# One stream of weights moved ahead of a block, one product laid beside another stream, and longer rows for three loads, in an eight-core layer kernel

## The chip, the cores and the metric

The program runs on the 8 cores of one Trainium2 chip (trn2), one launch, with no exchange between cores. The metric is the device time of the slowest core in microseconds. All operands are float32 in HBM.

## The reference

One transformer layer over 256 tokens of width 2048, with three mixers beside each other and a gated sum:

```
h  = RMSNorm(x)
qa, ka, va, qb, kb, vb, bg, cg, xc = split(h @ w_in)       # 9 parts of 2048 columns
A  = softmax(qa ka^T * d^-0.5 + rel_bias[clip(distance)])  @ va   # 16 heads, chunks of 64 tokens
B  = rms_head((softmax(q1 k1^T) - lam * softmax(q2 k2^T)) @ vb) * 0.8    # 8 heads
C  = bg * causal_conv3(cg * xc)
gates = sigmoid(h @ w_gate + b_gate)                        # g_A, g_B, g_C
x  = x + (g_A*A + g_B*B + g_C*C) @ w_o
x  = x + relu(RMSNorm(x) @ w1)^2 @ w2                       # width 8192 in between
```

The bias of A depends on the distance of query and key, clipped at 128, so that for the oldest 64 of the 256 keys in a chunk's window it is one value for each head.

## The kernel before, in words

A core takes one chunk of 64 query tokens with the 256 tokens (its window) that they can see, and half of the heads. Eight cores cover 4 chunks and 2 halves. Each core streams about 305 tiles of weights from HBM, 128 rows by 2048 columns of float32 (1 MiB) each, and uses each tile once.

**The ring.** `raw` has 8 slots (`RING`). SP, the queue that issues every DMA, walks `LOADS`, the order in which `weight_loads` lists the tiles. Before it issues tile n it waits until tile n-8 is used up (`wait_for_slot`). So TensorE (PE) may be at most 8 tiles behind SP, and these 8 are either landed and unused, or on their way.

**The order of the tiles.** Four pairs come (`PAIRS`): in each, 16 "own" tiles (a projection of the core's 64 tokens: queries of B, gate of B, queries of A, gate of A) alternate with 8 "keys" tiles (keys of B or A for the 256 tokens, rounded by ScalarE (ACT) into `w_hi`, with the rest by VectorE (DVE) in `w_lo`, `window_step`). After pair 1 stands the stream `c_g` (`BETWEEN`); after pair 3 stand the streams of `SOLO`: `x_c`, `g_c`, `v_b`, `b_g`, `v_a0`, `o0`, `v_a1`, `o1`, then the MLP's `up0` to `down3`. A stream has 16 tiles, or 8 where it is one of `HALF_LOADS` or `o0`, `o1`.

**Work of PE beside the streams.** `own_step` multiplies one tile (4 matmuls), `halo_step` adds 32 earlier tokens for `c_g` and `x_c`. For the values the kernel first forms the probabilities times h ("mixing", `mix_h`, 6 matmuls of 128x512), then multiplies the values' weights with that (`value_step`). The products `y_b`, `y_a0`, `y_a1` have 16 tiles each. `ROUNDS` and `MIX_H_AT` say beside which stream they stand: y_b beside `g_c`, y_a0 beside `b_g`, y_a1 beside `v_a0` and `o0`. The probabilities of A and B are turned by `turn_probs` (names pT_a, pT_b).

**Two side banks.** Every small product (a turned tile, a bias row, a tile of scores, a mixed tile) goes to one of two PSUM banks, in turn, by the list `SIDE`. PE waits until the bank's earlier content was read by ACT or DVE.

**Other names.** `acc_own` and `acc_win` are the accumulators. `wide` holds the relative bias `rel` for A (`load_rel`, 64 rows by 8 heads by 256 values twice), `x_own` a copy of the core's own tokens out of `x` (`copy_own_x`), and `x` the window. POOL adds the mask to `rel` and does the convolution (`convolve`).

Of the kernel before, what the change touches and what calls it, by code (L numbers as in the profile page):

```python
# [34 lines left out]
AFTER_PAIR, BETWEEN = 1, "c_g"  # L35
# [3 lines left out]
SOLO = ["x_c", "g_c", "v_b", "b_g", "v_a0", "o0", "v_a1", "o1", "up0", "up1", "down0", "up2", "down1", "up3",  # L39
# [14 lines left out]
def weight_loads(kt):  # L54

    order = []
    for i in range(PAIRS):
        for k2 in range(kt // 2):
            order += [("own", i, 2 * k2), ("keys", i, k2), ("own", i, 2 * k2 + 1)]
        for name in ([BETWEEN] if i == AFTER_PAIR else SOLO if i == PAIRS - 1 else []):  # L60
            order += [("solo", name, k) for k in range(loads_of(name, kt))]
    return order
# [8 lines left out]
def build_trunk(nc, t):  # L71
# [12 lines left out]
    EXT = t["rel_ext"].shape[1]  # L84
# [14 lines left out]
    ROUNDS = {"g_c": "y_b", "b_g": "y_a0", "v_a0": "y_a1", "o0": "y_a1"}  # L99
    BESIDE_V, BEFORE_O = 4, 8  # L100
    MIX_H_AT = {name: {k: [k - 1, k] for k in range(1, KT, 2)} for name in ("g_c", "b_g")}
# [4 lines left out]
    READS = ["g_c", "v_b", "b_g", "v_a0", "v_a1"]  # L106

    ctx = ExitStack()
    with ctx:
# [19 lines left out]
        spare = sb("spare", [P, D])  # L129
# [7 lines left out]
        x_own = sb("x_own", [P, HALF])  # L137
# [21 lines left out]
        ident, gains_norm, gains, pick, lam_cols, tap_cols = columns(first, [P, 2 * KT, 4, 2, 4, 3 * KT])  # L159
# [8 lines left out]
        rel = wide[:, 0:2, :].rearrange("p a (m k) -> p (a m) k", k=WINDOW)  # L168
# [6 lines left out]
        x1, hid = spare[:, 0:HALF], spare[:, HALF:D]  # L175
        squares = hid
# [7 lines left out]
        def mixed(k):  # L184
# [8 lines left out]
                  "b_g": acc_own[:, :], "v_a0": acc_win[:, 0, :], "o0": acc_win[:, 1, :], "v_a1": acc_own[:, :],  # L193
# [8 lines left out]
        x_in = [sem(f"x_in{i}") for i in range(4)]  # L202
# [8 lines left out]
        solo_read, halo_read = sem("solo_read"), sem("halo_read")  # L211
        side_full = [sem(f"side_full{i}") for i in range(2)]
# [23 lines left out]
        def units(name, n, first=0):  # L236
# [4 lines left out]
                + units("kT", 4, 4 * KEYS_B1) + units("scores_b", 4)  # L241
                + units("bias_a", 2) + units("kT", 4, 4 * KEYS_A0) + units("qT_a", 2)
                + units("pT_b", 2) + units("bias_c", 2) + units("kT", 4, 4 * KEYS_A1) + units("scores_a", 4)
                + units("y_b", KT) + units("uT", 2) + units("uhT", 1) + units("pT_a", 4) + units("convT", 2)
                + units("y_a0", KT)
# [56 lines left out]
        def _(sp):  # L302
# [17 lines left out]
            def copy_own_x():  # L320
                for i in range(4):
                    sp.wait_ge(x_in[i], 16)
                for h in range(2):
                    sp.dma_start(x_own[h * CHUNK:(h + 1) * CHUNK, :], x[CHUNK:P, NB - 1, h * HALF:(h + 1) * HALF]) \
                        .then_inc(x_own_in, 16)
# [10 lines left out]
            for i in range(4):  # L336
# [24 lines left out]
        def _(pe):  # L361
# [45 lines left out]
            def turn_x(i):  # L407
                if i % 2 == 0:
                    pe.wait_ge(x_in[i // 2], 16)
# [56 lines left out]
            def mix_h(name, k):  # L466
# [9 lines left out]
                heads = slice(first, first + 4)  # L476
                for b in range(NB):
# [937 lines left out]
```

## Time and profile before

| | us |
|---|---|
| median of 3 runs | 986.34 |
| lowest of them | 986.05 |
| the profiled execution's own time | 987.16 |
| span of its slowest core (core 5), first to last instruction | 985.6 |
| spans of all cores | 976.2 to 985.6 |

The trace is of core 5. Its span leaves 1.6 us of the execution's own time outside. The highest of the three runs, 1077.74 us, stands apart from the other two. Times in the rows are microseconds from the span's start. The granted clock is that of TensorE, 1.00 at 2.4 GHz, and 0.991 to 0.997 in the mean of each core.

### The profile page before, as it was taken

How to read it: one execution, taken by the hardware profiler on the slowest of the kernel's cores; microseconds unless marked ns; L12 is line 12 of the kernel's file. 1: busy time of each engine (PE TensorE's matmuls, PEld its weight loads, DVE VectorE, ACT ScalarE, POOL GpSimd, SP SyncE). 2: the span in 40 equal slices, each digit the busy share in tenths (PEclk: the TensorE clock that was granted, in tenths of full speed). 3: DMA queues.
4: the chain of work that ended last, by engine and by line, in shares of the span. 5: the costliest groups of instructions: out<-in, count | busy, mean ns of one | idle time of the engine just before them, and what ended most of it. 6: DMA issues, size and time to landing. Idle time of an engine off the chain costs nothing.

```text
span 985.6 us, 11089 instructions; the slowest of 8 cores (976.2 to 985.6 us)
## 1 busy us (share of the span) xinstructions
PE 838.0 (85%) x4300; PEld 410.5 (42%) x4300; DVE 156.4 (16%) x208; ACT 199.0 (20%) x444; POOL 33.3 (3%) x20
## 2 busy tenths in 40 slices
PE   3999998999999999999999999987666667665666
PEld 1656565434556565234555458462112122121121
DVE  2242321203332213112111112011000000000000
ACT  2241732422425523512121011000000000000000
POOL 0000100200000100100040000000000000000000
PEclk9999999999999999999999999999999999999999
DMA  8999999999999999889999999999999999999996
GB/s 270 335 318 339 339 290 346 342 342 326 339 341 340 335 332 330 280 277 322 343 342 337 334 343 332 338 342 336 341 339 341 341 330 346 340 339 337 345 338 214
DMA packets 46719, 323.96 MB, mean 329 GB/s; under 512 B 5062, under 2 KB 6214, under 8 KB 7884
## 3 DMA queue, kind: packets, MB, share of 16 engines
q1 hardware_dynamic: 46668, 323.25, 97.8%
q8 instruction: 36, 0.59, 0.2%
q14 instruction: 15, 0.12, 0.0%
HBM read 322.44 MB, written 0.26 MB: 327 GB/s over the span
## 4 chain that ended last, share of the span: by engine, by line
PE 48%; DMA 48%; SPq 2%; ACT 1%; issue 1%; DVE 0%; ACTq 0%; DVEq 0%
DMA raw<-weights_dram 48%; PE acc_own L366 16%; PE acc_win L366 6%; PE acc_win L494 4%; PE acc_win L391 4%; PE acc_win L392 3%; PE acc_win L393 3%; PE acc_win L380 3%; PE side L478 2%; PE side L479 2%; PE side L480 2%; PE side L404 1%; SPq L344 1%; PE side L452 1%; PE side L505 1%
## 5 line engine op out<-in xcount | busy, mean ns | idle before, releaser
L366 PE MATMUL acc_own<-raw,own_h 128*64 128x512 f32 x896 | 212.8, 610 | 14.8 <-DMA raw<-weights_dram 11.8
L366 PE MATMUL acc_win<-raw,kT 128*64 128x512 f32 x512 | 125.9, 609 | 65.7 <-DMA raw<-weights_dram 65.2
L366 PEld LDWEIGHTS acc_own<-raw,own_h 128*64 128x64 f32 x896 | 60.7, 138 | 131.8 <-issue 130.1
L961 DVE TENSOR_TENSOR w_lo<-raw,w_hi 128x1024 fp32r<-128x1024 f32 x64 | 77.9, 1225 | 220.4 <-ACT w_hi L703 207.5
L703 ACT ACTIVATE w_hi<-raw 128x1024 fp32r<-128x1024 f32 x64 | 67.0, 1055 | 191.3 <-DMA raw<-weights_dram 113.3
L391 PE MATMUL acc_win<-w_hi,hT_hi 128*128 128x512 f32 x256 | 103.5, 404 | 0.0
L392 PE MATMUL acc_win<-w_hi,hT_lo 128*128 128x512 f32 x256 | 100.0, 390 | 0.0
L393 PE MATMUL acc_win<-w_lo,hT_hi 128*128 128x512 f32 x256 | 99.9, 390 | 0.0
L366 PEld LDWEIGHTS acc_win<-raw,kT 128*64 128x64 f32 x512 | 36.5, 137 | 149.5 <-issue 149.5
L366 PE MATMUL acc_own<-raw,kT 128*64 128x512 f32 x256 | 62.0, 601 | 37.7 <-DMA raw<-weights_dram 37.7
L366 PE MATMUL acc_win<-raw,own_h 128*64 128x512 f32 x256 | 60.2, 610 | 6.7 <-DMA raw<-weights_dram 4.6
L391 PEld LDWEIGHTS acc_win<-w_hi,hT_hi 128*128 128x128 f32 x256 | 48.1, 188 | 35.9 <-issue 26.8
L393 PEld LDWEIGHTS acc_win<-w_lo,hT_hi 128*128 128x128 f32 x256 | 48.0, 188 | 10.4
L392 PEld LDWEIGHTS acc_win<-w_hi,hT_lo 128*128 128x128 f32 x256 | 48.2, 188 | 9.0
L366 PEld LDWEIGHTS acc_own<-raw,kT 128*64 128x64 f32 x256 | 18.3, 136 | 80.1 <-issue 80.1
L1261 DVE TENSOR_TENSOR kT<-acc_win,kT 128x512 f32<-128x512 f32 x1 | 0.7, 692 | 286.6 <-PE acc_win L366 286.6
L478 PE MATMUL side<-w_hi,hT_hi 128*128 128x512 f32 x96 | 40.0, 417 | 0.0
L479 PE MATMUL side<-w_hi,hT_lo 128*128 128x512 f32 x96 | 37.7, 392 | 0.0
L480 PE MATMUL side<-w_lo,hT_hi 128*128 128x512 f32 x96 | 37.4, 389 | 0.0
L366 PEld LDWEIGHTS acc_win<-raw,own_h 128*64 128x64 f32 x256 | 18.0, 139 | 42.3 <-issue 42.3
L380 PE MATMUL acc_win<-raw,own_h 128*32 128x512 f32 x256 | 30.8, 598 | 0.0
L478 PEld LDWEIGHTS side<-w_hi,hT_hi 128*128 128x128 f32 x96 | 18.0, 187 | 19.9 <-issue 16.7
(135 smaller groups left out, 497.3 us busy)
## 6 DMA issues: line engine op xcount, KB each, us to landing
raw<-weights_dram SPq DMA_DIRECT2D x303, 1024.0 KB, 21.1
x<-xw_dram SPq DMA_DIRECT2D x4, 512.0 KB, 9.1
wide<-rel_ext_dram SPq DMA_DIRECT2D x2, 512.0 KB, 21.1
raw<-weights_dram SPq DMA_DIRECT2D x2, 512.0 KB, 19.9
x_own<-x SPq DMA_DIRECT2D x2, 256.0 KB, 19.7
consts<-consts_dram SPq DMA_DIRECT2D x1, 384.0 KB, 22.8
out_dram<-kT SPq DMA_DIRECT2D x1, 256.0 KB, 2.6
first<-first_dram SPq DMA_DIRECT2D x1, 109.0 KB, 2.2
```

The lines of the kernel that those rows point to most:

```text
L344: sp.dma_start(slot, rows).then_inc(full, 16)
L366: done = nc.tensor.matmul(acc[h * CHUNK:(h + 1) * CHUNK, c * N:(c + 1) * N], stationary, moving[:, (h * cols + c) * N:(h * cols + c + 1) * N],
L380: done = nc.tensor.matmul(acc_halo[name][j * HALO:(j + 1) * HALO, :], own_h[:, k, 0:HALO], moving[:, j * N:(j + 1) * N], start=(k == 0), s ...
L391: nc.tensor.matmul(o, hT_hi[:, k, tokens], w_hi[:, r, cols], start=(k == 0), stop=False)
L392: nc.tensor.matmul(o, hT_lo[:, k, tokens], w_hi[:, r, cols], start=False, stop=False)
L393: done = nc.tensor.matmul(o, hT_hi[:, k, tokens], w_lo[:, r, cols], start=False, stop=(k == KT - 1))
L478: nc.tensor.matmul(o, h_hi[:, b, tile], pT_hi[:, heads, b, :], start=(b == 0), stop=False)
L479: nc.tensor.matmul(o, h_lo[:, b, tile], pT_hi[:, heads, b, :], start=False, stop=False)
L480: done = nc.tensor.matmul(o, h_hi[:, b, tile], pT_lo[:, heads, b, :], start=False, stop=(b == NB - 1))
L494: done = nc.tensor.matmul(acc[h * CHUNK:(h + 1) * CHUNK, m * width:(m + 1) * width], mixed(k)[:, (2 * m + h) * CHUNK:(2 * m + h + 1) * CHU ...
L703: nc.scalar.activation(w_hi[:, n % SPLIT, :], raw[:, slot_of("keys", i, k // 2), (k % 2) * HALF:(k % 2 + 1) * HALF], ACT.Copy).then_inc(sp ...
L961: nc.vector.tensor_tensor(w_lo[:, n % SPLIT, :], raw[:, slot_of("keys", i, k // 2), (k % 2) * HALF:(k % 2 + 1) * HALF], w_hi[:, n % SPLIT, ...
```

## The change

- **Long rows.** x is loaded as 2 DMAs of 128 rows of 8 KB in place of 4 DMAs with rows of 2 KB; `turn_x(0)` waits for both. The relative bias comes as a table made on the host, only for the 192 nearer keys: 128 rows of 6 KB in one DMA, in place of 1024 rows of 1 KB in two. The far 64 keys get a column value (`far_bias`). `x_own` isn't copied out of `x` in pair 0 but loaded from HBM into `u`, after the fifth tile of `v_a0`, as 128 rows of 4 KB.
- **Order.** `b_g`'s 16 tiles stand right behind `c_g`'s, ahead of pair 2. The turning of B's second keys and B's scores move from `c_g` to `b_g`, the turning of B's probabilities from `x_c` to pair 2 (into `spare`, a buffer of its own). b_g's product is read out by DVE into `bg` when its stream ends, and POOL multiplies it into g_C.
- **Mixing.** y_a0 stands beside `v_b`. A's probabilities are turned at steps 10 and 12 of `g_c`, in place of steps 4 to 7 of `v_b`.

```diff
-AFTER_PAIR, BETWEEN = 1, "c_g"
+AFTER_PAIR, BETWEEN = 1, ("c_g", "b_g")
-SOLO = ["x_c", "g_c", "v_b", "b_g", "v_a0", "o0", "v_a1", "o1", "up0", "up1", "down0", "up2", "down1", "up3",
+SOLO = ["x_c", "g_c", "v_b", "v_a0", "o0", "v_a1", "o1", "up0", "up1", "down0", "up2", "down1", "up3",
-    ROUNDS = {"g_c": "y_b", "b_g": "y_a0", "v_a0": "y_a1", "o0": "y_a1"}
+    ROUNDS = {"g_c": "y_b", "v_b": "y_a0", "v_a0": "y_a1", "o0": "y_a1"}
...
-                for h in range(2):
-                    sp.dma_start(rel[h * CHUNK:(h + 1) * CHUNK, :, :],
-                                 bass.AP(t["rel_ext"].tensor, h * MH * EXT + CHUNK + 1,
-                                         [[1, CHUNK], [EXT, MH], [1, WINDOW]])).then_inc(rel_in, 16)
+                sp.dma_start(rel_flat[:, 0:MH * NEAR], t["rel_near"]).then_inc(rel_in, 16)
...
-            for i in range(4):
-                cols = slice(i * N, (i + 1) * N)
-                sp.dma_start(x[:, :, cols], xw[:, :, cols]).then_inc(x_in[i], 16)
+            for b in range(NB):
+                sp.dma_start(x[:, b, :], xw[:, b, :]).then_inc(x_in[b], 16)
...
-                    copy_own_x()
+                elif at == ("solo", "v_a0", 4):
+                    load_own_x()
...
-                if name == BETWEEN:
-                    if 8 <= k < 12:
-                        turn_keys(KEYS_B1, k - 8)
-                    elif k >= 12:
-                        scores("b", k - 12)
+                if name == "b_g":
+                    if k < 4:
+                        turn_keys(KEYS_B1, k)
+                    elif 6 <= k < 10:
+                        scores("b", k - 6)
                 elif name == "x_c":
-                    if k == 0:
-                        for i in range(2):
-                            turn_probs("b", i)
-                    elif k in (3, 5):
+                    if k in (3, 5):
...
+                elif name == "g_c":
+                    if k in (10, 12):
+                        for i in range(2):
+                            turn_probs("a", k - 10 + i)
...
+            def b_gate_out():
+                dve.wait_ge(*stream_done("b_g"))
+                nc.vector.tensor_scalar(bg[:, :], acc_of["b_g"], r_own[:, 0:1], None, MUL).then_inc(bg_read, 1)
...
+            pool.wait_ge(gate_done, 3)
+            pool.wait_ge(bg_read, 1)
+            nc.gpsimd.tensor_tensor(gC[:, :], gC[:, :], bg[:, :], MUL).then_inc(gates_c, 1)
```

On PE, at the start of the stream `v_b`, before. A row is the source line, the instruction, what it writes and reads, and the shape; a number after x is a repeat. L404 is a turned tile, L494 a `value_step`:

```order
L404 MATMUL side<-first,u 128x128 [waits own_read,side_read1]
L404 MATMUL side<-first,u 128x128 x3
L494 MATMUL acc_win<-raw,x 64x256 [waits win_read_dve,halo_read,raw_full0,side_read1]
L494 MATMUL acc_win<-raw,x 64x256 x7
L404 MATMUL side<-first,u 128x128 [waits side_read0]
L404 MATMUL side<-first,u 128x128 x3
L494 MATMUL acc_win<-raw,x 64x256 [waits raw_full1,side_read0]
L494 MATMUL acc_win<-raw,x 64x256 x7
L404 MATMUL side<-first,uh 128x128 [waits halo_read,side_read1]
```

The same place in the changed kernel, from the second turned tile on (L411 is now the turned tile, L503 the `value_step`, L487 to L489 the mixing):

```order
L411 MATMUL side<-first,u 128x128 [waits side_read0]
L411 MATMUL side<-first,u 128x128 x3
L503 MATMUL acc_win<-raw,x 64x256 [waits raw_full1,side_read0]
L503 MATMUL acc_win<-raw,x 64x256 x7
L487 MATMUL side<-w_hi,hT_hi 128x512 [waits side_read1,side_read0,h_split_lo]
L488 MATMUL side<-w_hi,hT_lo 128x512
L489 MATMUL side<-w_lo,hT_hi 128x512
L487 MATMUL side<-w_hi,hT_hi 128x512
L488 MATMUL side<-w_hi,hT_lo 128x512
L489 MATMUL side<-w_lo,hT_hi 128x512
L487 MATMUL side<-w_hi,hT_hi 128x512 [waits side_read0]
```

Twelve matmuls of mixing, two tiles of y_a0, now stand behind every second step of `v_b`, each with a wait for a side bank.

On DVE, between pair 1 and pair 2, before (L1046 is `row_max` of B's scores, L961 the rest of rounded key weights, L1050 to L1062 the reciprocals and the difference of B's probabilities):

```order
L1046 TENSOR_REDUCE neg_max<-s 128x8 [waits side_read1,side_read0]
L961 TENSOR_TENSOR w_lo<-raw,w_hi 128x1024 [waits split_hi,win_done] x7
L1050 RECIPROCAL r_sum_b<-row_sum 128x8 [waits exp_done]
L1058 SCALAR_TENSOR_TENSOR lam_ratio<-row_sum,neg_lam,r_sum_b 128x4 [waits rsum_done,lam_diff]
L1062 SCALAR_TENSOR_TENSOR s<-s,lam_ratio 128x256 [waits ratio_done]
```

And in the changed kernel:

```order
L1063 TENSOR_REDUCE neg_max<-s 128x8 [waits side_read1,side_read0]
L1067 RECIPROCAL r_sum_b<-row_sum 128x8 [waits exp_done]
L1075 SCALAR_TENSOR_TENSOR lam_ratio<-row_sum,neg_lam,r_sum_b 128x4 [waits rsum_done,lam_diff]
L1079 SCALAR_TENSOR_TENSOR s<-s,lam_ratio 128x256 [waits ratio_done]
L1079 SCALAR_TENSOR_TENSOR s<-s,lam_ratio 128x256 x3
L1088 TENSOR_TENSOR gB<-gB,consts 128x1024 [waits prep_done,gate_done]
L1146 TENSOR_SCALAR bg<-acc_win,r_own 128x1024 [waits own_done]
L976 TENSOR_TENSOR w_lo<-raw,w_hi 128x1024 [waits split_hi,win_done] x4
```

All of B's softmax, and the read of b_g's accumulator, now stand ahead of pair 2's first rounded weights.

## Rows read from the trace of the kernel before

**Rows 1.** The page, 40 equal slices of 24.6 us each.

```profile
PE   3999998999999999999999999987666667665666
DMA  8999999999999999889999999999999999999996
GB/s 270 335 318 339 339 290 346 342 342 326 339 341 340 335 332 330 280 277 322 343 342 337 334 343 332 338 342 336 341 339 341 341 330 346 340 339 337 345 338 214
DMA packets 46719, 323.96 MB, mean 329 GB/s; under 512 B 5062, under 2 KB 6214, under 8 KB 7884
```

**Rows 2.** Stretches of core 5: busy time, PEclk, DMA share, GB/s.

```profile
2.00:12.00 10.00, 1.94 (x8) 1.57 (x8) 0.00 (x0) 2.05 (x4) 0.00 (x0) 1.00 0.90 227
12.00:42.00 30.00, 24.39 (x100) 13.54 (x100) 10.93 (x21) 8.70 (x15) 0.00 (x0) 1.00 1.01 338
58.00:72.00 14.00, 13.86 (x65) 8.23 (x63) 4.27 (x11) 5.82 (x8) 0.00 (x0) 1.00 1.01 311
134.00:148.00 14.00, 14.00 (x67) 8.73 (x64) 2.45 (x2) 3.27 (x4) 0.00 (x0) 1.00 1.03 252
235.00:305.00 70.00, 68.91 (x297) 40.03 (x298) 22.39 (x23) 25.39 (x37) 0.00 (x0) 1.00 1.00 336
311.20:389.90 78.70, 78.70 (x348) 47.63 (x349) 21.16 (x20) 32.44 (x88) 4.54 (x2) 1.00 1.00 333
390.90:446.50 55.60, 53.71 (x311) 16.55 (x312) 12.51 (x15) 20.93 (x62) 2.90 (x1) 0.97 0.89 285
446.50:498.70 52.20, 52.20 (x226) 26.04 (x227) 7.40 (x10) 10.69 (x25) 0.00 (x0) 1.00 1.00 335
588.70:609.30 20.60, 20.44 (x281) 18.22 (x280) 4.67 (x5) 1.38 (x2) 0.00 (x0) 1.00 1.01 328
609.30:643.00 33.70, 32.66 (x149) 18.40 (x148) 5.73 (x11) 4.73 (x7) 0.00 (x0) 1.00 1.00 342
700.00:950.00 250.00, 161.80 (x674) 48.93 (x672) 0.00 (x0) 9.23 (x12) 0.00 (x0) 0.99 1.00 340
```

**Rows 3.** L344's weight loads, issue to landing: issued in 390:446, in 700:950.

```profile
DMA to landing us min/median/max: 7.5/9.0/10.9
DMA to landing us min/median/max: 20.8/22.8/24.1
```

**Rows 4.** The page, DMA issues: out, in, count, KB each, us to landing.

```profile
raw<-weights_dram SPq DMA_DIRECT2D x303, 1024.0 KB, 21.1
x<-xw_dram SPq DMA_DIRECT2D x4, 512.0 KB, 9.1
wide<-rel_ext_dram SPq DMA_DIRECT2D x2, 512.0 KB, 21.1
x_own<-x SPq DMA_DIRECT2D x2, 256.0 KB, 19.7
```

**Rows 5.** SP's timeline behind the bias load: start, us.

```profile
125.57 9.05 SPq L344 DMA_DIRECT2D raw<-weights_dram  x1
```

**Rows 6.** PE's timeline, the waits of four places; in brackets the idle time.

```profile
284.28 1.94 PE L366 MATMUL acc_own<-raw,own_h 128*64 128x512 f32 x8 [0.18 <-DMA raw<-weights_dram]
...
411.56 0.63 PE L404 MATMUL side<-first,keys 128*128 128x128 f32 x4 [1.89 <-ACT keys L775]
...
535.04 1.94 PE L366 MATMUL acc_own<-raw,own_h 128*64 128x512 f32 x8 [1.81 <-DMA raw<-weights_dram]
...
656.58 1.97 PE L494 MATMUL acc_own<-raw,kT 128*64 128x128 f32 x32 [0.89 <-DMA raw<-weights_dram]
```

**Rows 7.** Pieces of the chain that ended last: start, us, what.

```profile
504.48 3.60 PE acc_win L494 x32
508.08 0.59 PE side L404 x4
...
546.58 0.43 PE side L478
...
549.56 3.58 PE acc_own L366 x16
```

More of the change, by code:

```diff
@@ L97, in build_trunk @@
     TURNED = turned_tiles(KT)
-    ROUNDS = {"g_c": "y_b", "b_g": "y_a0", "v_a0": "y_a1", "o0": "y_a1"}
+    ROUNDS = {"g_c": "y_b", "v_b": "y_a0", "v_a0": "y_a1", "o0": "y_a1"}
     BESIDE_V, BEFORE_O = 4, 8
-    MIX_H_AT = {name: {k: [k - 1, k] for k in range(1, KT, 2)} for name in ("g_c", "b_g")}
+    MIX_H_AT = {name: {k: [k - 1, k] for k in range(1, KT, 2)} for name in ("g_c", "v_b")}
     MIX_H_AT["v_a0"] = {5 + 2 * j: [j, j + 1] for j in range(0, BESIDE_V, 2)}
@@ L104, in build_trunk @@
     VALUES = {"v_b": "y_b", "v_a0": "y_a0", "v_a1": "y_a1"}
-    READS = ["g_c", "v_b", "b_g", "v_a0", "v_a1"]
+    READS = ["g_c", "v_b", "v_a0", "v_a1"]
     ctx = ExitStack()
@@ L192, in build_trunk @@
         acc_of = {"c_g": acc_own[:, :], "x_c": acc_own[:, :], "g_c": acc_win[:, 0, :], "v_b": acc_win[:, 1, :],
-                  "b_g": acc_own[:, :], "v_a0": acc_win[:, 0, :], "o0": acc_win[:, 1, :], "v_a1": acc_own[:, :],
+                  "b_g": acc_win[:, 1, :], "v_a0": acc_win[:, 0, :], "o0": acc_win[:, 1, :], "v_a1": acc_own[:, :],
                   "o1": acc_win[:, 1, :]}
@@ L201, in build_trunk @@
         last_full = sem("last_full")
-        x_in = [sem(f"x_in{i}") for i in range(4)]
+        x_in = [sem(f"x_in{b}") for b in range(NB)]
         first_in, consts_in = sem("first_in"), sem("consts_in")
@@ L407, in turn_x @@
             def turn_x(i):
-                if i % 2 == 0:
-                    pe.wait_ge(x_in[i // 2], 16)
+                if i == 0:
+                    for b in range(NB):
+                        pe.wait_ge(x_in[b], 16)
                 turn("xT", i, [x[:, b, k * P:(k + 1) * P] for k in (2 * i, 2 * i + 1) for b in range(NB)])
@@ L556, in solo_side @@
                         scores("a", k - 12)
+                elif name == "g_c":
+                    if k in (10, 12):
+                        for i in range(2):
+                            turn_probs("a", k - 10 + i)
                 elif name == "v_b":
@@ L592, in wait_for_accumulator @@
             def wait_for_accumulator(name):
-                before_it = {"v_a0": "g_c", "o0": "v_b", "v_a1": "b_g", "up0": "v_a0", "up1": "v_a1"}
+                before_it = {"v_a0": "g_c", "o0": "v_b", "up0": "v_a0", "up1": "v_a1"}
                 if name == "c_g":
@@ L716, in x_squares @@
             def x_squares(b):
-                if b == 0:
-                    for i in range(4):
-                        act.wait_ge(x_in[i], 16)
-                else:
+                act.wait_ge(x_in[b], 16)
+                if b > 0:
                     act.wait_ge(ssx_done, 1)
@@ L836, in gate, with halo_turned_out @@
                 nc.scalar.activation(dst[:, :], dst[:, :], ACT.Sigmoid).then_inc(gate_done, 1)
+            def halo_turned_out():
+                act.wait_ge(*full_of("uhT", 0))
+                rows = bank_of("uhT", 0).rearrange("p (q j r) -> p j q r", q=4, j=4)
+                for h in range(2):
+                    done = nc.scalar.activation(uT[:, :, h, 0:2].rearrange("p (j q) c -> p j q c", j=2),
+                                                rows[:, 2 * h:2 * h + 2, :, HALO - 2:HALO], ACT.Copy)
+                done.then_inc(read_of("uhT", 0)[0], 1)
             def square_sums_b():
@@ L890, in _ @@
                     normalise_keys(KEYS_B1)
+                    c_gate_out()
                     for j in range(4):
                         keys_out(KEYS_B1, j)
-                    c_gate_out()
+                    gate("g_b", gB)
+                    exponentials("b")
                     for n in range((i + 1) * KT, (i + 1) * KT + SPLIT):
                         round_weights(n)
-            for i in range(2):
-                probs_high("pT_b", i)
             key_squares(KEYS_A1)
@@ L911, in _ @@
             for k in range(0, KT, 2):
+                if k in (10, 12):
+                    for i in range(2):
+                        probs_high("pT_a", k - 10 + i)
                 mixed_out("y_b", k)
@@ L1224, in _ @@
             mix_b()
-            for k in range(1, KT, 2):
-                mixed_out("y_a0", k)
             mix_c()
```

159 lines of the change are left out of this document (90 added, 69 removed).

## Prediction

> **What bounds the kernel now.** I read the slices of the page first. The DMA engines are busy at nine tenths or more in 36 of 40 slices and move about 340 GB/s; the low slices are the first (270), the sixth (290) and slices 17 and 18 (280, 277) [rows 1]. 324 MB at 340 GB/s are 953 us of 985.6, so the kernel is bound by its loads, and what can be won stands in those few slices: about 30 us, with the start and the end of the program in it. A change of 2%, 19.7 us, is about what a measurement of this kernel tells from no change.
>
> Then I read single stretches. In the undisturbed ones a 1 MiB tile takes 1.0486/0.336 = 3.12 us (235:305) [rows 2]. At 134:148 the engines are busy all the time but move only 252 GB/s: the bias with its 1 KB rows. SP itself sits 9.05 us in the issue behind it [rows 5]. At 390.9:446.5 it is another thing: the DMA share is 0.89 and the rate 285, while PE is busy 53.7 of 55.6 us [rows 2]. There PE is late and the ring runs dry: a tile lands 9.0 us after its issue, where it needs 22.8 when seven others are ahead of it [rows 3]. So the buffer between PE and the loads is worth some 13 us, and once it is used up, PE's time is the kernel's time, until PE waits for loads again. PE catches up at three places that matter here: 284.28, just before pair 3; 535.04, at the end of `v_b` and the beginning of `b_g`; 656.58, the last tile of `v_a1` [rows 6]. Behind 656.58 the loads alone decide, and nothing of the change lies there but one load that moves.
>
> **The change part by part, long rows.** x: in 2:12 the rate is 227 against 338 just behind it [rows 2], so 10 x (1 - 227/338) = 3.3 us at most; part of that is the first load's own latency. I take 2.5, with 0 and 3.3 as bounds. `turn_x(0)` now waits for all of x; PE's first work comes a little later, and the first weights arrive later than that anyway. Own x out of pair 0: 58:72 lost 14 x (1 - 311/338) = 1.1 us, and its 0.52 MB [rows 4] took 1.6: 2.7 us. Bias: 134:148 lost 14 x (1 - 252/338) = 3.6 us, and 1.05 MB become 0.79, another 0.8: 4.4 us. Together 9.6 us; if only bytes counted, it would be 0 + 1.6 + 0.8 = 2.4. All of it lies ahead of pair 3, where the loads pace PE, so it moves pair 3's start.
>
> The Trainium skill ("DMA: Bandwidth & Descriptors", "Why small descriptors are slow (HBM only)") lets a packet cost about 3 cycles beside its 32-byte beats, and exempts copies within SBUF. By that, 1 KB rows would lose only 3 in 35 and the sum of the three would be near 3 us; the 252 GB/s of the bias stretch speaks against it, and the measured row decides for me. The rival that this gives is worked out below from bytes alone.
>
> **The order.** b_g's 16 tiles, 16 x 3.12 = 49.9 us of loads, move ahead of pair 2. Beside them PE has 8 pairs of steps at 3.58 [rows 7] and eight small products, some 35 us in all by my estimate, and `c_g` loses its side work. So PE, which comes late out of pair 1, has 15 us to catch up within `b_g` and waits for loads in what is left of them. That changes no time: the loads run on. The clock should stay: the MLP's stretch has PE busy 161.8 of 250 us at a granted clock of 0.99 [rows 2]. B's softmax on ACT and DVE has the six steps behind the scores at step 9, 6 x 3.12 = 18.7 us, to itself, and the read into `bg` is one instruction of 1024 columns, covered by pair 2's first tiles, which come 3.12 us apart. Turning B's probabilities in pair 2 (0.9 us of PE) is covered, because PE waits for loads there (284.28) [rows 6]. Were that cover gone, it would cost its 0.9.
>
> The price stands later. Before, the 49.9 us of b_g's loads stood beside 28.6 us of its own steps and 24 of mixing, behind `v_b`, where PE had just caught up. Now the mixing stays in the block behind pair 3 and the loads are gone from it. From pair 3's start to the end of `o0` PE never catches up, and its time counts in full:
> - start of pair 3: 311.2 + 49.9 - 9.6 = 351.5
> - pair 3, unchanged: 78.7 [rows 2]
> - `x_c`: 55.6 [rows 2]. The 1.0 us of turning ahead of it is gone. The wait of 1.89 for the normalised keys [rows 6] stays: ACT gets to them only after the bias that PE makes at step 5.
> - `g_c`: 52.2 [rows 2] and four turned tiles at 0.59 [rows 7] = 54.6
> - `v_b`: 16 steps at 1.80 (3.60 for two), five turned tiles at 0.59, and 16 mixed tiles at 1.49 (549.56 - 546.58 for two) [rows 7]: 28.8 + 3.0 + 23.8, with 0.5 for the gate's sigmoid, which ACT has ahead of the first turned tile: 56.1
> - `v_a0` and `o0` with y_a1's mixing: 20.6 and 33.7, unchanged [rows 2]
>
> The sum is 650.8 for the end of `o0`, where it was 643.0: 7.8 us later. Over `x_c` to `o0` PE needs 220.6 us for 64 tiles that take 199.7 to load. The last tile of `o0` is used up 3.0 us before that end, at 647.8; its slot is refilled by the last tile of `v_a1`, which lands 7.5 to 9.0 us later [rows 3]: 655.8. Before, PE waited for that tile until 656.58 [rows 6]. From there both kernels have the same 104 tiles of loads. So the end moves by -0.7 us. Own x's new load (1.6 us of engine time) falls into the stretch where PE, not the loads, sets the pace, so I cost it at nothing; issued where the queue is full it would cost 1.6.
>
> POOL's product g_C times b_g follows the convolution, where POOL has nothing else to do, and DVE needs it only when `v_b` is at step 13. I cost it at nothing; if DVE had to wait for it, the two banks of step 12 and 13 would stay full and PE with them, which is a case of the last rival below.
>
> So 987.16 - 0.7 = 986.5 for the profiled execution; that lies 0.8 above the median of the runs, so 985.6 against the median. I say 985.5: 9.6 us are won at the front and given back behind pair 3.
>
> **The rivals.** *The loads keep the pace.* If PE's block were shorter than its rows say, the front's 9.6 us would be kept, and so would the loss at 390.9:446.5, 55.6 x (1 - 285/338) = 8.7, less own x's 1.6: 987.2 - 16.7 = 970.5, 970 against the median. For it: the loads bound the rest. Against it: PE would have to save 21 us over `x_c` to `o0`, and `g_c` shows it busy for 52.20 of 52.20 us. 0.08.
>
> *Long rows give only their bytes.* Then pair 3 starts 7.2 us later, and PE's block with it: 985.5 + 7.2 = 992.7. For it: the slices around the sixth are no higher than 340 in the mean, but a core that loads less for a while may leave its share to others and get it back, which a single slice can't tell. Against it: the engines are at 1.03 in 134:148 and at 1.01 in 58:72, so what they lose there they lose by their own work. 0.10.
>
> *The side banks become the wait; the other side.* In `v_b` each mixed tile needs a bank that ACT or DVE must have emptied, and ACT has the gate's sigmoid, the turned tiles, the halo and, in `g_c`, A's probabilities between them. PE is the kernel's time there, so each wait goes straight to the end. Mixing with 3.58 us between its pairs shows no wait in `g_c` (52.20 busy). In the changed `v_b` it is likewise 3.6 us apart. If each of the 8 pairs waited 1 us, the end would be 993.5; if five places had a wait like that of `x_c`, 1.89 us and a slower piece behind it (some 3.5 in all), 985.5 + 17.5 = 1003. It turns slower by 2% only from 20 us of such waits on. 0.16, nearly all of it below 1003.
>
> **How the numbers follow.** The forecast, 985.5 with its own range of 980 to 990 (x at 0 or 3.3, the refill at 7.5 or 9.0, `v_b` within 3 us), has 0.66. The range that holds 8 in 10 goes from 978, into the gap to the first rival, to 995, which takes in the second and the mild form of the third. Faster by 2% would be under 966.6, below even the first rival: 0.02. Slower by 2% is over 1006: 0.03. Within: 0.95.
>
> **What would show it.** In the changed profile: no slice near 290 in the sixth place; pair 3 starting near 351; the DMA rate under 320 not for 50 us but, on and off, from about 430 to 655; PE without a wait for loads in that block, and the issue-to-landing time near 9 us in it; PE waiting for loads again in `v_a1`. The forecast is wrong if pair 3 starts much later than 351 (long rows), if PE waits for loads inside `g_c` or `v_b` (first rival), or if `v_b` takes over 58 us (third).

## The result and the profile after

| | before | after |
|---|---|---|
| median, us (18 runs each) | 987.6 | 989.94 |
| ratio of undisturbed runs | 1 | 1.0028, 95% interval 1.0015 to 1.004 |
| own time of the profiled execution | 987.16 | 987.79 |
| span of its slowest core (core 5 in both) | 985.6 | 986.2 |
| mean span of the eight cores | 981.2 | 983.0 |

The change costs 0.28%, some 2.8 us, which is within 2% and yet clearly not a gain. The forecast was a gain of 0.8 us. The time lies inside the range (978 to 995), but it moved the other way. In many executions some cores show a lower granted clock and end 10 us and more later, whatever the kernel: the ratio leaves these executions out, and "undisturbed" in the experiments means the cores with a granted clock above 0.984.

The page of the changed kernel, 40 slices of 24.7 us, to be read against [rows 1]:

```profile
PE   3999999998689999999999999998877787666566
PEclk9999999999999999999999999997878888999999
DMA  8999999999999999998999899999999999999996
GB/s 271 339 341 338 331 341 342 336 338 337 342 337 341 338 341 337 339 320 289 314 342 314 293 305 332 321 313 343 338 342 338 343 342 333 345 342 344 328 342 219
DMA packets 45007, 323.70 MB, mean 328 GB/s; under 512 B 5014, under 2 KB 5142, under 8 KB 5916
```

The sixth slice is at 341, where it was 290: the slow stretch of the bias is gone. PE has a gap in slices 10 to 12, `b_g`. And the two low slices of before (280, 277) have become a trough of nine, from 320 down to 289 and on to 313, slices 18 to 27 but one.

Stretches of core 5: busy time, PEclk, DMA share, GB/s. Each answers to one in [rows 2]; the five in the middle are pair 3, `x_c`, `g_c`, `v_b` and `v_a0`, to within 2 us:

```profile
2.00:12.00 10.00, 0.00 (x0) 0.00 (x0) 0.00 (x0) 0.00 (x0) 0.00 (x0) 1.00 0.94 245
58.00:72.00 14.00, 14.00 (x66) 8.36 (x66) 6.63 (x14) 7.47 (x10) 0.71 (x1) 1.00 0.99 339
134.00:148.00 14.00, 14.00 (x66) 9.60 (x65) 2.45 (x2) 4.32 (x6) 0.00 (x0) 1.00 1.00 341
351.00:429.00 78.00, 78.00 (x346) 46.66 (x345) 22.34 (x20) 33.86 (x90) 4.54 (x2) 1.00 1.00 337
429.00:485.00 56.00, 54.11 (x319) 17.70 (x317) 12.41 (x21) 20.62 (x59) 2.90 (x1) 1.00 0.91 302
485.00:540.00 55.00, 53.86 (x241) 27.32 (x238) 10.52 (x15) 12.80 (x29) 0.00 (x0) 1.00 0.97 328
540.00:596.00 56.00, 55.66 (x375) 37.56 (x375) 8.49 (x11) 9.51 (x16) 12.79 (x6) 1.00 0.92 295
596.00:616.50 20.50, 20.50 (x282) 18.27 (x281) 6.35 (x13) 3.08 (x10) 1.02 (x1) 1.00 1.00 351
660.00:840.00 180.00, 141.56 (x566) 44.74 (x564) 5.76 (x12) 6.37 (x9) 0.66 (x1) 0.81 1.00 339
```

In 134:148 it is 341 GB/s against 252, in 58:72 339 against 311, in 2:12 245 against 227. In the block PE is busy all but 1.9 us of `x_c`, 1.1 of `g_c` and 0.3 of `v_b`, and it is the loads that pause. The time from issue to landing of the weight loads (now L350) says the same over the whole block; issued in 430:655 and in 700:950:

```profile
DMA to landing us min/median/max: 5.5/8.9/12.5
DMA to landing us min/median/max: 21.3/22.6/23.9
```

Before, the median in 430:655 was 16.5, and 9.0 only in `x_c` [rows 3]. PE's timeline on core 5 (start, us, what, in brackets the idle time and what ended it) at the borders of the sum and at PE's waits:

```profile
277.98 3.37 PE L373 MATMUL acc_own<-raw,own_h 128*64 128x512 f32 x8 [4.03 <-DMA raw<-weights_dram]
...
352.56 1.94 PE L373 MATMUL acc_own<-raw,own_h 128*64 128x512 f32 x8
...
452.05 0.63 PE L411 MATMUL side<-first,keys 128*128 128x128 f32 x4 [1.89 <-ACT keys L787]
...
519.03 0.63 PE L411 MATMUL side<-first,s 128*128 128x128 f32 x4 [0.57 <-DVE kT L1040]
...
540.72 0.60 PE L411 MATMUL side<-first,u 128*128 128x128 f32 x4
...
546.00 0.47 PE L487 MATMUL side<-w_hi,hT_hi 128*128 128x512 f32 x1 [0.34 <-ACT uT L807]
...
596.38 1.86 PE L503 MATMUL acc_win<-raw,x 128*64 128x128 f32 x30
...
656.96 7.16 PE L503 MATMUL acc_own<-raw,kT 128*64 128x128 f32 x128
...
700.12 2.33 PE L373 MATMUL acc_win<-raw,kT 128*64 128x512 f32 x8 [0.40 <-DMA raw<-weights_dram]
```

Between 277.98 and 700.12 PE waits for no load that cost it 0.3 us or more. Before, it caught up at 284 (by 0.18 us), at 535 and at 656 [rows 6]. What PE waited for from 60 us to pair 3, with total, number of times and longest: the kernel before (60:311), then the changed kernel (60:351), both core 5:

```profile
PE acc_own L366 <- DMA raw<-weights_dram: 4.5, 4, 3.1
PE acc_own L366 <- ACT u L743: 1.5, 1, 1.5
PE acc_own L366 <- ACT q L739: 0.5, 1, 0.5
```

```profile
PE acc_win L373 <- DMA raw<-weights_dram: 10.5, 11, 1.5
PE acc_own L373 <- DMA raw<-weights_dram: 7.6, 5, 4.0
```

All 18.1 us of the second lie between 206 and 278: in the end of `c_g`, in `b_g` and at pair 2's first own tiles. In the timeline above, the last row but one is the second half of `v_a1`: four tiles without a pause, where PE before stood still for each of the last two.

### The profile page after: what moved, and what is told of

Read it like the earlier page. It is cut to its first block, busy times and chain, and to the rows that moved or that the text cites. A ratio compares the mean times of both kernels' runs of the same rounds, so it can differ in the third digit from the quotient of the medians.

```text
span 986.2 us, 11093 instructions; the slowest of 8 cores (980.4 to 986.2 us)
## 1 busy us (share of the span) xinstructions
PE 855.5 (87%) x4300; PEld 414.4 (42%) x4300; DVE 157.8 (16%) x216; ACT 199.4 (20%) x444; POOL 34.8 (4%) x22
## 4 chain that ended last, share of the span: by engine, by line
PE 60%; DMA 37%; ACT 1%; issue 1%; DVE 1%; SPq 0%; DVEq 0%; ACTq 0%
DMA raw<-weights_dram 36%; PE acc_own L373 16%; PE acc_win L373 9%; PE acc_win L398 6%; PE acc_win L399 6%; PE acc_win L400 6%; PE acc_win L503 4%; PE side L487 3%; PE acc_win L387 2%; PE side L488 2%; PE side L489 2%; PE side L411 2%; PE acc_own L503 1%; DMA x<-xw_dram 1%; PE side L514 1%
## 5 line engine op out<-in xcount | busy, mean ns | idle before, releaser
L373 PE MATMUL acc_own<-raw,own_h 128*64 128x512 f32 x768 | 180.9, 607 | 8.3 <-DMA raw<-weights_dram 8.2
L373 PE MATMUL acc_win<-raw,kT 128*64 128x512 f32 x512 | 137.8, 662 | 51.7 <-DMA raw<-weights_dram 51.2
L373 PE MATMUL acc_win<-raw,own_h 128*64 128x512 f32 x384 | 92.2, 618 | 12.4 <-DMA raw<-weights_dram 10.5
L373 PEld LDWEIGHTS acc_own<-raw,own_h 128*64 128x64 f32 x768 | 51.3, 138 | 112.8 <-issue 112.2
L373 PE MATMUL acc_own<-raw,kT 128*64 128x512 f32 x256 | 68.3, 655 | 31.6 <-DMA raw<-weights_dram 31.6
L373 PEld LDWEIGHTS acc_win<-raw,own_h 128*64 128x64 f32 x384 | 27.6, 140 | 65.3 <-issue 65.3
L487 PE MATMUL side<-w_hi,hT_hi 128*128 128x512 f32 x64 | 26.6, 415 | 0.3 <-ACT uT L807 0.3
L488 PE MATMUL side<-w_hi,hT_lo 128*128 128x512 f32 x64 | 25.1, 392 | 0.0
L959 ACT ACTIVATE wide<-acc_win,r 128x1024 f32<-128x1024 f32 x2 | 2.2, 1114 | 113.0 <-PE acc_win L373 113.0
L489 PE MATMUL side<-w_lo,hT_hi 128*128 128x512 f32 x64 | 24.9, 390 | 0.0
```

What stands on the lines that cost most here:

```text
L373: done = nc.tensor.matmul(acc[h * CHUNK:(h + 1) * CHUNK, c * N:(c + 1) * N], stationary, moving[:, (h * cols + c) * N:(h * cols + c + 1) * N],
L487: nc.tensor.matmul(o, h_hi[:, b, tile], p_hi_T[:, heads, b, :], start=(b == 0), stop=False)
L488: nc.tensor.matmul(o, h_lo[:, b, tile], p_hi_T[:, heads, b, :], start=False, stop=False)
L489: done = nc.tensor.matmul(o, h_hi[:, b, tile], p_lo_T[:, heads, b, :], start=False, stop=(b == NB - 1))
```

## Experiments

Beside the ratio of a whole chip, where there is one, the table gives the mean span of the undisturbed cores, against the same of the kernel before on the same chip. Where a kernel ran on several chips, the values stand in the order of the runs.

| kernel | undisturbed cores, us against before (before = 976.6 to 987.7) | ratio of the chip |
|---|---|---|
| changed kernel, again | +2.8, +2.5, +4.3 | 0.9996 [0.9958, 1.0034]; 0.9999 [0.9973, 1.0025]; 1.0028 [1.0000, 1.0056] |
| long rows alone, old order | -3.7, -4.2, -4.2 | |
| b_g behind pair 3, the rest changed | -10.1, -8.5, -10.3 | 0.9863 [0.9838, 0.9889] |
| bias of `x_c` two steps earlier | +1.9, +1.0 | 0.9960 [0.9914, 1.0006] |
| lighter y_a0 | -2.4 | |
| short x and short bias rows | +5.6 | |
| own x copied too | +4.6 | 1.0027 [1.0003, 1.005] |
| bias from the old source | +6.1 | 1.0056 [1.0039, 1.0072] |
| bias rows of 768 B, odd addresses | +5.9 | 1.0054 [1.0038, 1.007] |
| bias rows of 768 B, round addresses | +5.8 | 1.0039 [1.0017, 1.0062] |
| short rows of x | +5.4 | 1.0039 [1.0016, 1.0063] |

A difference here is good to 1.0 to 1.4 us, that of the lighter y_a0 to 1.8 (95% intervals over the executions). The changed kernel by itself is +2.5 to +4.3, which agrees with the first comparison; its three ratios leave room for no change at all.

**The front alone.** The kernel before with the long rows and the late load of own x, streams in the old order (cut here and below to the lines that carry the edit; the rest makes the near and far bias fit):

```diff
-                for h in range(2):
-                    sp.dma_start(rel[h * CHUNK:(h + 1) * CHUNK, :, :], bass.AP(t["rel_ext"].tensor, ...
+                sp.dma_start(rel_flat[:, 0:MH * NEAR], t["rel_near"]).then_inc(rel_in, 16)
...
-            for i in range(4):
-                sp.dma_start(x[:, :, cols], xw[:, :, cols]).then_inc(x_in[i], 16)
+            for b in range(NB):
+                sp.dma_start(x[:, b, :], xw[:, b, :]).then_inc(x_in[b], 16)
...
-                    copy_own_x()
+                elif at == ("solo", "v_a0", 4):
+                    load_own_x()
```

> The kernel before with the long rows alone: x in 2 loads of 8 KB rows, the near bias in one load of 6 KB rows, own x from HBM behind the fifth tile of v_a0; the order of streams and the mixing as before. My theory (the front is won, and PE's block behind pair 3 gives it back only because of the new order): PE's block keeps its length and starts 8.9 us earlier, as the landings of the changed kernel show, less 1.6 us for own x's load, so about -7 us against the kernel before, -10 against the changed one. Rival 1 (long rows give only their bytes): -1 to -2 us. Rival 2 (the end is set by something behind the block, such as the lower clock in the MLP's streams, whatever the front does): 0.

> The long rows alone, again, on another chip if there is one. The first time the four cores of the undisturbed die won 4 us where I expected 7: with faster loads PE no longer catches up before pair 3 (78.7 + 51 + 76.3 us of PE's time for pair 1, c_g and pair 2 against 64 tiles of 3.12), so it comes later into its block. By that: -4 to -5 us against the kernel before, and PE without a wait for loads between pair 1 and pair 3. Rival (own x's load in v_a0 costs the rest): PE waits for loads in pair 2 as before.

> The kernel before with only its long rows and the late load of own x, in the old order: -4 us against the kernel before, as twice so far, 0.996 as a ratio. My prediction's sum of the front (9.6 us), less what TensorE's block after pair 3 takes of it, would say -7.

Measured: -3.7, -4.2 and -4.2 us. The first expectation was nearly twice too high; the second, -4 to -5 with a PE that never waits for loads between pair 1 and pair 3, was met. All that PE waited for in 60:303 in the third run (core 7):

```profile
PE acc_own L364 <- ACT u L740: 1.5, 1, 1.5
```

No core of the three traces waits there for a load. The page of the third run, GB/s by slices:

```profile
GB/s 274 341 340 343 335 343 343 332 341 345 344 328 346 345 332 302 291 317 331 346 342 339 337 328 347 340 343 340 338 345 343 335 342 341 343 339 343 340 345 173
```

The sixth slice is whole, and behind pair 3 there is still the old trough (302, 291, 317). So the front has a worth of some 4 us with the old order, and the same chip says what the order adds to it: from 972.7 (long rows alone) to 981.2 (the changed kernel), +8.5 us. By the sum in the prediction it was 9.6 less 0.7, 8.9.

**b_g back behind pair 3.** All of the change but the place of `b_g` and of the small products around it: B's second keys and scores go back beside `c_g`; g_C's bias rows, A's second keys and A's scores stand beside `b_g`; A's probabilities are turned in `x_c`; y_a0 stays beside `v_b`. The lines that move the stream:

```diff
-AFTER_PAIR, BETWEEN = 1, ("c_g", "b_g")
+AFTER_PAIR, BETWEEN = 1, ("c_g",)
-SOLO = ["x_c", "g_c", "v_b", ...
+SOLO = ["b_g", "x_c", "g_c", "v_b", ...
```

> The changed kernel with b_g's stream behind pair 3 in place of behind c_g: the side work of c_g as in the kernel before, B's probabilities turned at steps 10 and 11 of pair 2, g_C's bias, A's second keys and A's scores beside b_g, A's probabilities turned beside x_c, y_a0 beside v_b as in the change. PE then has b_g's 21 us of slack where it is latest. My theory (PE's sum of work against its loads, with a buffer of some 13 us, decides): PE comes late out of pair 3, catches up in b_g and x_c, and its excess over g_c, v_b, v_a0 and o0 (3 + 6 + 5 us) stays within the buffer: the front's 9 us are kept and the loss at x_c shrinks, -8 to -12 us against the kernel before. Rival (it is the mixing beside v_b that costs, wherever b_g stands): 0 to +3 us, with the rate of the loads down in v_b.

> The kernel with b_g's stream back behind pair 3 a second time, to have it beside the kernels before and after on another chip or in another state. If the first run told the truth, the undisturbed cores end 10 us before those of the kernel before and 13 us before those of the changed kernel, within 1.5 us.

> The kernel with b_g's stream back behind pair 3, a third time, for a ratio of the whole chip. In the two comparisons so far its undisturbed cores ended 10.0 and 8.5 us before those of the kernel before: the ratio should be 0.990 to 0.992, and 11 to 13 us under the changed kernel.

Measured: -10.1, -8.5 and -10.3 us against the kernel before, -12.9, -11.0 and -14.6 against the changed one; the ratio for the chip is 0.9863. That ratio rests on two undisturbed executions of the chip (970.55 and 970.17 us); it is a gain over both kernels, and less than 2% over the one before. PE does the same work as in the changed kernel, and the mixing stands beside the same stream, so the rival, that the mixing beside `v_b` costs wherever `b_g` stands (0 to +3 us), is out. The moved small products can't be the reason either: PE waits for ACT twice in this kernel around them, 1.52 and 1.77 us, where the changed kernel has the one wait of 1.89. The page of the third run (core 7), GB/s by slices, and the last two waits of over 0.3 us for a load ahead of the mixing of y_a0:

```profile
GB/s 281 340 340 341 337 341 342 335 343 343 341 328 345 343 327 321 326 344 344 338 334 348 345 305 347 346 344 340 337 346 342 337 339 346 338 342 342 342 341 206
```

```profile
440.87 1.94 PE L372 MATMUL acc_own<-raw,own_h 128*64 128x512 f32 x8 [0.59 <-DMA raw<-weights_dram]
...
472.03 1.94 PE L372 MATMUL acc_win<-raw,own_h 128*64 128x512 f32 x8 [0.68 <-DMA raw<-weights_dram]
```

In place of the trough of nine there are four slices under 330, three of them at 321 to 327 and one at 305. The stretch of `v_b`'s landings, 515:563, and the issue-to-landing time of loads issued in 464:513:

```profile
515.00:563.00 48.00, 47.66 (x306) 31.02 (x305) 6.45 (x8) 8.57 (x14) 12.79 (x6) 1.00 1.00 345
```

```profile
DMA to landing us min/median/max: 18.7/21.3/23.7
```

PE enters `v_b` with the ring full (21.3 us from issue to landing against 8.9), and the loads run at 345 GB/s in the stretch in which `v_b`'s tiles land, where in the changed kernel they run at 295 beside it. The slack of `b_g`, some 15 us by the sum, is taken here by a PE that is late: it waits for no load between 200 and 345 us on any core. In the changed kernel the slack is spent in waits (15.1 to 18.3 us on the eight cores from 200 to 278, PE's gap in slices 10 to 12) and lost.

**PE's own matmuls in the block.** If PE is the bound there, fewer matmuls must show at the end:

```diff
-                    nc.tensor.matmul(o, h_lo[:, b, tile], p_hi_T[:, heads, b, :], start=False, stop=False)
+                    if name != "y_a0":
+                        nc.tensor.matmul(o, h_lo[:, b, tile], p_hi_T[:, heads, b, :], start=False, stop=False)
```

> The changed kernel without the low part of h in the mixing of y_a0: 4 matmuls for each of the 16 tiles in place of 6, so that part of the computation is left out. PE does 32 matmuls of 0.23 us fewer beside v_b, 7.4 us. My theory: -6 to -7.4 us against the changed kernel, -4 against the kernel before. Rival 2 (loads or the end decide): 0. Rival 4 (beside v_b it is the emptying of the two side banks by ACT and DVE that paces PE, not its own matmuls): under -3 us, and PE shows waits for ACT and DVE there.

Measured: -2.4 us against the kernel before. The changed kernel stands at +2.5 to +4.3 on other chips, so this is 5 to 7 us under it, where the theory with PE as the bound had said 6 to 7.4 and the two rivals 0 and under 3. And a wait for ACT inside the block:

```diff
-                    if k in (3, 5):
-                        bias("c", k // 2 - 1)
+                    if k in (1, 3):
+                        bias("c", k // 2)
```

> The changed kernel with the two bias products of g_C at steps 1 and 3 of x_c in place of 3 and 5, so that ACT normalises the keys before PE wants to turn them. My theory (from pair 3 to the end of o0 PE's time is the kernel's time): the wait of 1.89 us and the slow piece behind it go, -3 to -3.5 us against the changed kernel, about 0 against the kernel before. Rival 2 (loads or the end decide): 0 against the changed kernel. Rival 3 (the wait only moves to another place in the block): -1 or less.

> The changed kernel with g_C's two bias products at steps 1 and 3 of x_c, again, beside the changed kernel. Theory (PE's time is the kernel's from pair 3 to o0): -3 to -3.5 us against the changed kernel. Rival (loads or the end decide): 0.

Measured: +1.9 and +1.0, or, beside the changed kernel on the second chip (+2.8), -1.8 us, not the 3 to 3.5 expected: PE's wait of 1.89 us for the normalised keys is worth about itself.

**What made the bias slow.** The prediction took the row's length. One kernel undid x and the bias together, three changed the bias alone at one length of row, one x alone, and one added the copy within SBUF:

```diff
 # short x and short bias rows; rows at round addresses (this line alone)
+                sp.dma_start(rel_near, t["rel_near"][:, :, 0:NEAR]).then_inc(rel_in, 16)
 # odd addresses: table rows of 257 values, read from the second value on
+                sp.dma_start(rel_near, t["rel_near"][:, :, 1:NEAR + 1]).then_inc(rel_in, 16)
 # old source: one table of 24 KB, a piece shifted by one value for each token
+                                 bass.AP(t["rel_ext"].tensor, h * MH * EXT + CHUNK + 1,
+                                         [[1, CHUNK], [EXT, MH], [1, NEAR]])).then_inc(rel_in, 16)
```

> The changed kernel with x back in 4 loads of 2 KB rows and the near bias in rows of 768 B; own x stays where the change put it, and so do order and mixing. My theory: the block's start moves later by what these rows cost, 3 to 5 us, and the end with it: +3 to +5 us against the changed kernel, +6 to +8 against the kernel before. Rival 1 (only bytes count): 0 against the changed kernel, for the bytes are the same.

> The changed kernel with only the relative bias back at the kernel before's source: 2 DMAs that read, for each token, a piece shifted by one element of a table of 24 KB (16 heads by 384 values), 1024 rows in all, here of 768 B (only the 192 nearer keys). If it is this source that slows the DMA engines, whatever the row's length, the core moves clearly less than 320 GB/s for some 14 us around 134:148, as the kernel before did (252), and the undisturbed cores end 1.5 to 3.5 us later than those of the changed kernel. If the row's length alone cost it, this kernel and the two with rows of a table of their own, of the same length, all lose alike.

> The changed kernel with the near bias as 1024 rows of 768 B from a table of its own (1 MB), in which each row starts 4 bytes behind a multiple of 1028 bytes, so that rows neither overlap nor start at round addresses. If it is the start address that costs the engines time, around 134:148 the rate is under 320 GB/s; if it is that all rows come out of one small region of 24 KB, or overlap, the rate stays at 335 to 345 here. The end moves by 0 to +2 us.

> The changed kernel with the near bias as 1024 rows of 768 B from a table of its own, each row starting at a multiple of 1024 bytes, x in long rows. My prediction took the length of the rows as the cause of the slow stretch: then some 1.5 to 3 us are lost here around 134:148 and at the end. The trace of the kernel that had these rows and the short x together showed 337 GB/s there, which says that nothing is lost: the rate stays at 335 to 345 and the end moves by less than 1 us.

> The changed kernel with x loaded again as 4 DMAs with rows of 2 KB, nothing else. My prediction gave the long rows of x 2.5 us; the first own tile's landing in the traces (16.0 before, 15.6 after, mean of the cores) says 0.4. By the first the end moves by +2.5 us against the changed kernel, by the second by less than 1 us.

Core 5 in 120:150, the old source, then odd and then round addresses (columns as above, the rate last):

```profile
120.00:150.00 30.00, 30.00 (x141) 18.82 (x140) 6.35 (x7) 11.87 (x26) 0.82 (x1) 1.00 1.00 315
```

```profile
120.00:150.00 30.00, 30.00 (x142) 18.82 (x140) 6.93 (x9) 12.80 (x24) 0.00 (x0) 1.00 1.00 333
```

```profile
120.00:150.00 30.00, 30.00 (x137) 18.36 (x137) 7.10 (x8) 13.87 (x27) 1.64 (x1) 1.00 0.99 340
```

All three load 1024 rows of 768 B. The rows at round addresses lose nothing; odd addresses lose 30 x (1 - 333/340) = 0.6 us; the old source 30 x (1 - 315/340) = 2.2 us. Core 5 is again only one core: in the mean of the eight the three rates are 323, 333 and 338, between the 304 of the kernel before and the 342 of the changed one with its rows of 6 KB. Against 342 the losses are 1.7, 0.8 and 0.4 us. So the length of the row was not the main cause. The small source, in which rows overlap, is the larger part of what was found; by the same mean the kernel before lost 3.3 us, and the rest of it goes with its longer rows with the 64 far keys, which no run here separates. At the end none of the four can be told from the others (+5.4 to +6.1). The changed kernel was +4.3 on the same chip in another set of runs, so each may cost 1 to 2 us there, good to about 1.6: less than the 4.4 of the sum, while the 2.5 for x lies at the edge.

> The changed kernel with one thing added: in pair 0, behind the gate biases, the own tokens are copied out of x within SBUF as 2 DMAs of 64 rows of 4 KB, as the kernel before does, here into a buffer that nothing reads; the late load stays. It prices the copy. By my sum's row (14 us at 311 GB/s in place of 338, and 0.52 MB) the end moves by +2.7 us against the changed kernel; if a copy within SBUF cost no more than its bytes, +1.6; the trace of the changed kernel, whose landings came 4 us nearer over this stretch, says +4. The loads pace TensorE there, and pair 3 starts later by the same amount.

```diff
+                for h in range(2):
+                    sp.dma_start(bg[h * CHUNK:(h + 1) * CHUNK, :], x[CHUNK:P, NB - 1, h * HALF:(h + 1) * HALF]) \
```

Measured +2.1 us against the changed kernel on the same chip (4.6 less 2.5). The stretch 58:72 on core 1, the changed kernel on that chip and then with the copy:

```profile
58.00:72.00 14.00, 14.00 (x67) 8.25 (x67) 6.94 (x15) 7.13 (x10) 1.40 (x1) 1.00 0.99 332
```

```profile
58.00:72.00 14.00, 12.75 (x58) 8.26 (x58) 4.10 (x10) 4.75 (x7) 0.00 (x0) 1.00 1.03 309
```

In the mean of the eight cores it is 333 and 323, a loss of 14 x (1 - 323/333) = 0.4 us; the prediction's 1.1 was read on core 5, whose 311 is the lowest rate of the eight before (mean 321). 2.1 lies between the 1.6 us of bytes alone and the 2.7 of my sum, and with 1.6 us of uncertainty it decides between them as little as against the trace's 4.

**The changed kernel again**, as the partner of these on their chips:

> The changed kernel once more, beside the others on one chip, so that they can be compared core by core. Every theory: +2 to +4 us against the kernel before.

> The changed kernel unaltered, so that the two others of this call have it on their own chip: +3.3 us against the kernel before on an undisturbed die, as in the first two comparisons, within 1.5 us.

> The changed kernel unaltered beside the two others: 1.003 of the kernel before, as in three comparisons. If it comes out at 1.004 to 1.006 instead, as the four kernels with one load back did on another chip, then those four loads cost nothing at the end, each.

## Why the prediction was wrong

**The block behind pair 3 came out as summed.** On core 5:

| | forecast | measured |
|---|---|---|
| pair 3 starts | 351.5 | 352.6 |
| `v_b` starts | 540.4 | 540.7 |
| `v_a0` starts | 596.5 | 596.4 |
| `o0` ends | 650.8 | 649.9 |
| last tile of `v_a1` lands | 655.8 | 656.8 |

Some of this agreement is luck: from pair 3's start to the end of `o0` PE took 297.4 us, not 299.3, and the last tile of `v_a1` landed 9.7 us after its issue on this core (8.4 in the mean of the cores), not 8. Pair 3's start is 352.56 against 311.19, that is 49.9 later by b_g and 8.5 earlier by the front (8.1 in the mean of the eight cores, 8.9 by their landings; 9.6 forecast). The loads did not keep the pace (the first rival), and the side banks cost 2 x 0.57 and 0.34 us in `g_c` and `v_b` (the third rival: 8 or 17.5). That PE's matmuls are the time there is shown by the lighter y_a0, and that it is the missing slack of `b_g` by the kernel with `b_g` behind pair 3.

**The step that failed is the front's term:** "Together 9.6 us ... All of it lies ahead of pair 3, where the loads pace PE, so it moves pair 3's start." The sum set 9.6 us won against 8.9 given back, so its sign hung on the 9.6. On one chip the long rows alone move the end by -4.2 us (-3.7 and -4.2 on two others), and order and mixing add +8.5, as summed. So it is -4.2 + 8.5 = +4.3 there, in place of -9.6 + 8.9 = -0.7. The waits show a reason: the loads pace PE ahead of pair 3 only here and there. In 60:311 they kept it waiting 4.5 us on core 5, and 2.9 in the mean of the eight cores; the wait of 0.18 us at 284.28, which the prediction read as PE catching up, is found on two of the eight cores only. With the long rows in the old order PE waits for no load there at all: it sets the pace itself, and what the loads win beyond that does not reach pair 3.

**The balance was also taken on one core.** "Before, PE waited for that tile until 656.58 ... So the end moves by -0.7 us." 656.58 is core 5, and core 5 was the latest of the eight. The same wait in the trace of before on cores 1, 2, 3 and 6:

```profile
655.88 1.97 PE L494 MATMUL acc_own<-raw,kT 128*64 128x128 f32 x32 [1.76 <-DMA raw<-weights_dram]
```

```profile
651.03 1.97 PE L494 MATMUL acc_own<-raw,kT 128*64 128x128 f32 x32 [0.95 <-DMA raw<-weights_dram]
```

```profile
653.65 1.97 PE L494 MATMUL acc_own<-raw,kT 128*64 128x128 f32 x32 [1.47 <-DMA raw<-weights_dram]
```

```profile
649.21 1.97 PE L494 MATMUL acc_own<-raw,kT 128*64 128x128 f32 x32 [1.02 <-DMA raw<-weights_dram]
```

Cores 0, 4, 5 and 7 are at 654.28, 654.98, 656.58 and 653.38, so the mean is 653.6. The sum starts from core 5 too: its pair 3 begins at 311.19, where the cores lie between 305.55 and 311.97, with a mean of 309.6. So core 5 was later than the mean by 3.0 us at the wait, but only by 1.6 at pair 3's start. With the mean at both ends the forecast's own sum gives 655.8 - 1.6 - 653.6 = +0.6, not -0.7, and with the front at 8.1 in place of 9.6 it gives +2.1. Measured in the two profiled executions: the mean landing of that tile moved by 1.8 (653.4 to 655.2) and the mean span by 1.8. On core 5 alone the front's 8.5 turns -0.7 into +0.4, and the span moved by 0.6.

**Another statement missed:** that PE waits for loads again in `v_a1`. It does so only at 700.12 (689.9 in a later profile, core 1, with the clock at full speed). The loads run at 313 GB/s in slice 27 and are back at 343 in slice 28, from 666 us, while PE is still late. In the mean of the cores the last tile of `v_a1` lands 1.8 us later than before, the last of `up0` 2.2, and the end is 1.8 later, so PE's being late in `o1` and `up0` cost little.

**The front's terms one by one.** x gave 0.4 us at the first tile's landing (16.0 to 15.6 in the mean of the cores). In the changed kernel with short rows of x PE is 2.5 us later at the end of pair 1 (178.3 against 175.8), which is the size that was forecast, but only 0.1 at pair 2's first key tile (279.7 against 279.6): the waits ahead of pair 2 take it up. At the end it was 1.1. Own x measured 2.1 against 2.7. The bias's 4.4 rested on the wrong cause and measured 1.8 for the source. "Long rows give only their bytes", the second rival, is near for the bias as far as the length goes, and not for the source.

**The Trainium skill** ("DMA: Bandwidth & Descriptors", "Why small descriptors are slow (HBM only)") charges a few cycles for each packet on top of its bytes, and the prediction set the 252 GB/s of the bias stretch against it. The rows of 768 B at round addresses, 340 GB/s in 120:150 on core 5 and 338 against 342 in the mean of the cores, side with the page on length: 1024 of them lose some 0.4 us. On its exemption of copies within SBUF the copy of own x says nothing, since its rows of 4 KB are not short.

**What stays open:** how the two traces of the sum compare with the experiments, which ran on other chips. The kernel before ends at 981.2 in the mean of the cores of its profiled execution, at 976.6 to 977.9 on three chips of the experiments and at 987.7 on a fourth. The changed kernel goes with it: 984.6 in the mean over the undisturbed executions of the first comparison (983.0 in the profiled one), 980.7 and 981.2 on two of the three chips, 990.2 on the fourth. So chips differ by more than the change, and a trace from one should not be set against a trace from another: by that the long rows alone would be worth 7.9 us at the end (981.2 less 973.3) and 7.0 to 7.6 at PE's start of pair 3, the 7 that was expected, and against the kernel before on the same chip they are worth 3.7 to 4.2. The kernel before has no trace on those chips, so which of its waits are shorter there is not known. Own x's late load was costed at nothing, and that was not tried by itself.

## What to carry to other kernels

Slack is worth something only at a place where the engine that needs it is already late: a load-heavy stream moved to where TensorE keeps up is waited out, and the same stream ahead of the compute-heavy block fills the ring for it (11 to 15 us between the two places here, on three chips). A saving ahead of that place counts only as far as the engine really waited there, so add up its waits before pricing one. When a sum of one engine's time is compared with a wait in a trace, take both ends of the sum on all cores, since the one core that the profile shows is the one that came late. And before a slow DMA stretch is put down to the length of its rows, look at what the rows are read from.

## What the runs showed of the hardware

- **The clock.** In the first profile of the changed kernel the granted clock is 1.00 up to 660, after some 380 us (278 to 656) of PE busy nearly without a pause. It is 0.66 in 665:675, then holds 0.81, which is neither of the levels 1.2 and 2.4 GHz (0.50 and 1.00), but for a short dip, until it is back at 1.00 from 840 on:

```profile
665.00:675.00 10.00, 7.37 (x24) 2.89 (x26) 1.26 (x4) 0.60 (x1) 0.00 (x0) 0.66 1.00 344
680.00:835.00 155.00, 121.51 (x434) 35.30 (x432) 3.94 (x7) 5.77 (x8) 0.66 (x1) 0.81 1.00 339
840.00:950.00 110.00, 71.30 (x304) 21.58 (x300) 0.00 (x0) 4.62 (x6) 0.00 (x0) 1.00 1.00 339
```

  In a later profile of the same kernel, core 1, the stretch 660:840 reads:

```profile
660.00:840.00 180.00, 121.57 (x616) 43.22 (x612) 5.76 (x12) 6.37 (x9) 0.66 (x1) 1.00 1.00 341
```

  "The clock should stay" held there and not in the first. It cost nothing that can be seen: the loads run at 339 and 341 GB/s in the two, PE has the room, and in the undisturbed executions of the first comparison the 100 spans of cores with a clock of up to 0.984 have a mean of 984.6 us, the 28 with a higher one 984.7.
- **A source of 24 KB.** 1024 rows of 768 B out of one small table, overlapping: 315 GB/s beside the weights in 120:150 (323 in the mean of the cores, 314 to 338), against 340 (mean 338) out of a table of 1 MB.
- **The spread of the cores.** One program with nothing exchanged: the last wait for `v_a1` lay 7.4 us apart before (649.21 to 656.58), and the start of pair 3 already 6.4 us (305.55 to 311.97).
